# Joining six of seven first-stage MLP products into 512-column matmuls, grouped by size

**Profile.** The page is one execution under the profiler, slowest core; times in us unless marked ns, Lnnn a source line. Parts: engine busy times, 40 slices in busy tenths (PEclk is TensorE's granted clock), DMA queues, the critical chain, the costliest instruction groups (busy, mean ns, idle before and its releaser), DMA issues.

```text
span 1248.0 us, 18840 instructions
## 1 busy us (share of the span) xinstructions
PE 1238.0 (99%) x7158; PEld 1080.1 (87%) x7158; DVE 954.8 (77%) x1232; ACT 768.1 (62%) x1064; POOL 297.0 (24%) x330
## 2 busy tenths in 40 slices
PE   9999999999999999999999999999999999999997
PEld 6788888898898988989898889898889889898896
DVE  6588647599778697798666797567898967869678
ACT  6688755577564575665656645456667647456474
POOL 2343653111221112101141212231221122111220
PEclk9999999999999999999999999999999999999999
DMA  7367567788998989974968588879589899898992
GB/s 243 100 135 164 138 148 195 202 212 195 219 225 219 233 185 217 223 218 114 223 136 197 133 226 180 210 156 232 104 221 244 206 199 224 223 233 201 207 220 98
DMA packets 147978, 238.93 MB, mean 191 GB/s; under 512 B 51104, under 2 KB 72872, under 8 KB 147888
## 3 DMA queue, kind: packets, MB, share of 16 engines
q0 software_dynamic: 32352, 102.79, 43.8%
q1 hardware_dynamic: 115232, 134.60, 34.3%
q10 hardware_dynamic: 304, 0.33, 0.1%
HBM read 127.57 MB, written 2.11 MB: 104 GB/s over the span
## 4 chain that ended last, share of the span: by engine, by line
PE 88%; DVE 5%; ACT 2%; DMA 2%; issue 2%; SPq 0%; POOL 0%; POOLq 0%; DVEq 0%; ACTq 0%
PE banks L1042 21%; PE banks L1421 12%; PE banks L1010 11%; PE banks L969 6%; PE banks L1489 6%; PE banks L1211 5%; PE banks L1002 5%; PE banks L1371 5%; PE banks L1151 4%; PE banks L1005 2%; PE banks L1435 2%; PE banks L1313 2%; PE banks L1178 2%; PE banks L1385 1%; DMA raw_tiles<-raw_tiles 1%
## 5 line engine op out<-in xcount | busy, mean ns | idle before, releaser
L2295 DVE TENSOR_TENSOR w<-raw_tiles,w 128x1024 fp32r<-128x1024 f32 x312 | 371.3, 1221 | 54.6 <-ACT w L1631 54.5
L1631 ACT ACTIVATE w<-raw_tiles 128x1024 fp32r<-128x1024 f32 x312 | 315.1, 1051 | 123.7 <-PE banks L1042 59.7
L1042 PE MATMUL banks<-w,arena_q 128*128 128x512 f32 x1332 | 304.0, 389 | 0.0
L3284 POOL DMA_DIRECT2D raw_tiles<-raw_tiles x176 | 152.3, 907 | 627.9 <-DVE w L2295 392.5
L1042 PEld LDWEIGHTS banks<-w,arena_q 128*128 128x128 f32 x1332 | 249.4, 188 | 51.4
L1421 PE MATMUL banks<-w,h_ops 128*128 128x512 f32 x672 | 154.2, 390 | 0.0
L1421 PEld LDWEIGHTS banks<-w,h_ops 128*128 128x128 f32 x672 | 125.6, 188 | 25.7
L1010 PE MATMUL banks<-h_ops,w 128*128 128x256 f32 x1152 | 140.1, 283 | 0.0
L1010 PEld LDWEIGHTS banks<-h_ops,w 128*128 128x128 f32 x1152 | 139.4, 192 | 0.7
L1002 PE MATMUL banks<-h_ops,w 128*128 128x512 f32 x288 | 102.2, 399 | 0.2 <-DVE arena L2566 0.2
L969 PE MATMUL banks<-h_ops,w 128*128 128x256 f32 x672 | 82.0, 284 | 0.0
(11 more groups left out here) (247 smaller groups left out, 1865.5 us busy)
## 6 DMA issues: line engine op xcount, KB each, us to landing
raw_tiles<-raw_tiles POOLq DMA_DIRECT2D x176, 512.0 KB, 5.5
raw_tiles<-in_ffn_w_in SPq DMA_DIRECT2D x64, 512.0 KB, 6.2
raw_tiles<-in_ffn_w_out SPq DMA_DIRECT2D x64, 512.0 KB, 6.5
raw_tiles<-in_odd_w_in SPq DMA_DIRECT2D x32, 512.0 KB, 5.5
raw_tiles<-in_even_w_in SPq DMA_DIRECT2D x48, 256.0 KB, 3.3
raw_tiles<-in_odd_w_in SPq DMA_DIRECT2D x32, 256.0 KB, 5.1
raw_tiles<-in_odd_w_out SPq DMA_DIRECT2D x16, 512.0 KB, 5.9
raw_tiles<-raw_tiles POOLq DMA_DIRECT2D x20, 256.0 KB, 4.1
```

What stands on the lines that cost most here:

```text
L1042: mm = pe.matmul(bank[first + t][:, :], a_ring[a_slot(g, i)][:, a, k, P * t:P * t + P], w_slots[use_slot(use)][:, b, k, :], start=(starts ...
L1631: nc.scalar.activation(w_flat(use_slot(use), 0, half), raws[tile][:, 1024 * half:1024 * half + 1024], ACT.Copy).then_inc(m_hi, 1)
L2295: nc.vector.tensor_tensor(w_flat(use_slot(use), 1, half), raws[use_tile(key)][:, 1024 * half:1024 * half + 1024], w_flat(use_slot(use), 0, ...
L3284: pool.dma_start(raws[dst][:, part], raws[src][:, part], accum_op=ALU.add).then_inc(t_made[value][half], 16)
```

**Starting point.**

- median of 3 runs: 1249.66 us (1249.24 to 1250.8)
- profiled execution: 1249.76 us, span 1248.0 us
- TensorE matmul busy: 1238.0 us (99%)
- VectorE busy: 954.8 us (77%)
- ScalarE busy: 768.1 us (62%)
- mean granted TensorE clock: 0.999 of full speed

**Computes.**

```python
def _squared_relu_mlp(h, w1, w2):      # w1: 1024 x 4096, w2: 4096 x 1024
    return jnp.square(jax.nn.relu(h @ w1)) @ w2

h = _rms_norm(x, norm_ffn_g[layer])
x = x + _squared_relu_mlp(h, ffn_w_in[layer], ffn_w_out[layer])
```

**Patch.** Products 0, 4 and 6 of the first stage are joined as well; only product 5 keeps three matmuls of 256 columns. In a joined product, for each half b, the eight 512-column matmuls now come in a row, then the eight of 256 columns. The hi·lo and hi·hi halves of a joined product stand in separate columns of PSUM, so each newly joined product needs another addition on VectorE (`wide_cross` for product 0, `wide_x_cross` for 4, `wide_last` for 6), eight more per group; the last product is first copied by ScalarE (`last_copy`) and its relu reads the sum. The order of the weights' splits on both engines changes with that.

```diff
-WIDE = (1, 2, 3)
+WIDE = (0, 1, 2, 3, 4, 6)
...
                     elif i == 3:
+                        pe.wait_ge(cross_added[1], wide_count(g) + b + 1)
+                    elif i == 4:
                         pe.wait_ge(cross_added[0], wide_count(g) + b + 1)
-                    elif i == 4:
-                        pe.wait_ge(part_copied[0], 2 * g + b + 1)
...
+                    columns = [(bank[wide_bank(i, b) + m], P * (2 * b + m)) for m in range(2)]
+                    for dst, c in columns:
                         for k in range(4):
...
                             if i in WIDE:
                                 pe.matmul(dst.rearrange("p (q n) -> p q n", q=2), w_slots[use_slot(use)][:, 0, k, c:c + P],
                                           h_ops[:, H_BLOCK[op], :, k, :],
                                           start=(i < 3 and k == 0), stop=(k == 3), skip_group_check=True)
+                                continue
...
+                    if i in WIDE:
+                        for dst, c in columns:
+                            for k in range(4):
                                 mm = pe.matmul(dst[:, 0:256], w_slots[use_slot(use)][:, 1, k, c:c + P],
                                                h_ops[:, H_BLOCK[op], 0, k, :],
                                                start=False, stop=(k == 3), skip_group_check=True)
...
+            def last_copy(g, b):
+
+                act.wait_ge(p_done, use_done(first_use(g, 6), b))
+                act.wait_ge(a_lo, 7 * g)
+                nc.scalar.activation(hidden_part(0, b, HIGH), wide_part(6, b, LOW), ACT.Copy).then_inc(last_copied, 1)
...
                 operand_hi(g, 0)
                 operand_hi(g, 1)
-                w_hi(stage + 1, 1, 0)
-                relu_last(g, 0)
-                w_hi(stage + 1, 1, 1)
-                relu_last(g, 1)
+                if g % CHUNKS:
+                    last_copy(g, 0)
+                    last_copy(g, 1)
+                    w_hi(stage + 1, 1, 0)
+                    relu_last(g, 0)
+                    relu_last(g, 1)
+                    w_hi(stage + 1, 1, 1)
...
+            def wide_x_cross(g, tokens, b):
...
+                dve.wait_ge(p_done, use_done(first_use(g, 4), b))
+                nc.vector.tensor_tensor(v, v, wide_part(4, b, HIGH), ALU.subtract).then_inc(low_cross if low else high_cross, 1)
...
+            def wide_last(g, b):
+
+                v = hidden_part(0, b, HIGH)
+                dve.wait_ge(last_copied, wide_count(g) + b + 1)
+                nc.vector.tensor_tensor(v, v, wide_part(6, b, HIGH), ALU.add).then_inc(last_sum, 1)
...
                     add_product(g - 1, 6, 0)
                     add_product(g - 1, 6, 1)
+                    w_lo_both(stage, 1)
                     w_lo_both(stage, 2)
-                    w_lo_both(stage, 3)
+                    wide_cross(g, 0, 0)
+                    wide_cross(g, 0, 1)
+                    w_lo(stage, 3, 0)
                     wide_z(g, 0)
                     wide_z_cross(g, 0)
+                    w_lo(stage, 3, 1)
                     wide_z(g, 1)
                     wide_z_cross(g, 1)
...
+                    w_lo(stage, 6, 0)
+                    for b in range(2):
+                        wide_x_cross(g, LOW, b)
+                        wide_x_cross(g, HIGH, b)
+                        wide_x(g, LOW, b)
+                    w_lo(stage, 6, 1)
+                    w_lo(stage + 1, 0, 0)
                     wide_x(g, HIGH, 0)
                     wide_x(g, HIGH, 1)
...
                 hidden_operand_sum(g, S1)
+                if g % CHUNKS:
+                    w_lo(stage + 1, 0, 1)
                 operand_lo(g, 0)
                 operand_lo(g, 1)
-                hidden_operand_sum(g, S2)
-                w_lo_both(stage + 1, 1)
+                if g % CHUNKS:
+                    wide_last(g, 0)
+                    wide_last(g, 1)
+                    w_lo_both(stage + 1, 1)
+                    hidden_operand_sum(g, S2)
...
                     w_lo(stage + 2, 0, 1)
                     add_product(g, 5, 1)
-                    w_lo_both(stage + 2, 1)
```

More of the change, by code:

```diff
@@ L686, in trunk @@
         z_added = sem("z_added")
-        cross_added = [sem(f"cross_added{n}") for n in range(2)]
+        low_cross = sem("low_cross")
+        high_cross = sem("high_cross")
+        last_copied = sem("last_copied")
+        last_sum = sem("last_sum")
+        cross_added = [sem(f"cross_added{n}") for n in range(3)]
         m_square = sem("m_square")
@@ L989, in wide_first_stage @@
                     elif i == 3:
+                        pe.wait_ge(cross_added[1], wide_count(g) + b + 1)
+                    elif i == 4:
                         pe.wait_ge(cross_added[0], wide_count(g) + b + 1)
-                    elif i == 4:
-                        pe.wait_ge(part_copied[0], 2 * g + b + 1)
                     else:
                         pe.wait_ge(h_summed, 6 * g + 2 * (i - 4) + b + 1)
-                    for m in range(2):
-                        dst = bank[wide_bank(i, b) + m]
-                        c = P * (2 * b + m)
+                    columns = [(bank[wide_bank(i, b) + m], P * (2 * b + m)) for m in range(2)]
+                    for dst, c in columns:
                         for k in range(4):
-                            if b == 0 and m == 0 and k % 2 == 0:
+                            if c == 0 and k % 2 == 0:
                                 pe.wait_ge(m_lo, 2 * use + k // 2 + 1)
@@ L1004, in wide_first_stage @@
                                           start=(i < 3 and k == 0), stop=(k == 3), skip_group_check=True)
+                                continue
+                            for n, (p, q) in enumerate(PASSES):
+                                mm = pe.matmul(dst[:, 0:256], w_slots[use_slot(use)][:, p, k, c:c + P],
+                                               h_ops[:, H_BLOCK[op], q, k, :],
+                                               start=False, stop=(k == 3 and n == 2), skip_group_check=True)
+                    if i in WIDE:
+                        for dst, c in columns:
+                            for k in range(4):
                                 mm = pe.matmul(dst[:, 0:256], w_slots[use_slot(use)][:, 1, k, c:c + P],
@@ L1007, in wide_first_stage @@
                                                start=False, stop=(k == 3), skip_group_check=True)
[L1008 to L1013, removed]
                     mm.then_inc(p_done, 1)
@@ L1687, in relu_last @@
             def relu_last(g, b):
+                if g % CHUNKS:
+                    act.wait_ge(last_sum, wide_count(g) + b + 1)
+                    v = hidden_part(0, b, HIGH)
+                    nc.scalar.activation(v, v, ACT.Relu).then_inc(last_relu, 1)
+                    return
                 act.wait_ge(p_done, use_done(first_use(g, 6), b))
[L1690 to L1693, removed]
+                act.wait_ge(hs_lo, 8 * (g // CHUNKS) + 4)
+                nc.scalar.activation(hidden_part(0, b, HIGH), pair_of(FIRST_X, b), ACT.Relu).then_inc(last_relu, 1)
             def square(g, n):
@@ L1741, in mlp @@
                     w_hi_both(stage, 3)
-                    w_hi(stage, 4, 0)
+                    w_hi_both(stage, 4)
+                    part_copy(g, 1, 0)
                     relu(g, 0)
-                    w_hi(stage, 4, 1)
-                    part_copy(g, 1, 0)
                     square(g, 0)
@@ L1758, in mlp @@
                 operand_hi(g, 1)
-                w_hi(stage + 1, 1, 0)
-                relu_last(g, 0)
-                w_hi(stage + 1, 1, 1)
-                relu_last(g, 1)
+                if g % CHUNKS:
[5 more added lines that the diff above has]
+                    w_hi(stage + 1, 1, 1)
+                else:
+                    w_hi(stage + 1, 1, 0)
+                    relu_last(g, 0)
+                    w_hi(stage + 1, 1, 1)
+                    relu_last(g, 1)
                 square(g, 3)
@@ L2562, in wide_cross @@
             def wide_cross(g, n, b):
-                v = hidden_part(1, b, (HIGH, LOW)[n])
-                dve.wait_ge(part_copied[n + 1], 2 * g + b + 1)
-                nc.vector.tensor_tensor(v, v, wide_part(n + 2, b, HIGH), ALU.add).then_inc(cross_added[n], 1)
+                i, (j, tokens) = (0, 2, 3)[n], ((0, LOW), (1, HIGH), (1, LOW))[n]
+                v = hidden_part(j, b, tokens)
+                dve.wait_ge(part_copied[n], 2 * g + b + 1)
+                nc.vector.tensor_tensor(v, v, wide_part(i, b, HIGH), ALU.add).then_inc(cross_added[n], 1)
             def wide_z(g, b):
                 v = hidden_part(0, b, LOW)
-                dve.wait_ge(part_copied[0], 2 * g + b + 1)
+                dve.wait_ge(cross_added[0], wide_count(g) + b + 1)
                 dve.wait_ge(p_done, use_done(first_use(g, 1), b))
@@ L2579, in wide_z_cross @@
                 nc.vector.tensor_tensor(v, v, wide_part(1, b, HIGH), ALU.add).then_inc(h_summed, 1)
```

(20 more changed lines are left out.)

**Outcome.** The edit hardly moved the run time (+0.27%).

The changed kernel takes 1253.22 us (median of 10, 1252.33 to 1254.37) against 1249.74 us before: ratio 1.0027, 95% interval 1.0019 to 1.0036. It is slower by 3.5 us. Its profiled execution took 1252.33 us, span 1250.5 us (before 1248.0).

What follows compares the result with a forecast made beforehand. TensorE was taken to set the time: cheaper joined products save about 1.0 us a group, 6 us over six groups, less some 1.3 us for small waits, giving 1245 us, between 1241.5 and 1249.5.

Steps and rivals of the forecast that it cites:

- TensorE's pace: Joined products, eight matmuls of a size in a row: 5.55 us each, saving about 1.0 us a group, 6 us over six.
- The allowance for waits: Over the whole kernel, some 1.3 us in all taken off the saving for small waits.
- the operand parts of the second stage: VectorE's parts after the first operand's low part come about 1.7 us later than before, with their margin mostly used.
- the strongest way to a slower time: Last sums and late weight half hold the second stage up 1.7 us a group, 10 us against 6: 1254 us; slower 0.09.

**Why the prediction was wrong.**

The prediction was 1245 us, faster; the kernel takes 1253.2 us, 3.5 us more than before.

**TensorE's pace: right.** The prediction took 5.55 us for a joined product whose matmuls stand in rows of eight of a size. The trace shows 5.58 us, against 5.68 us joined and taken in turn and 5.76 us separate. The first stage of the group shown fell from 40.07 to 39.33 us, 0.74 us, where about 1.0 us was forecast; over six groups that is 4.4 us in place of 6, or 3.25 us once waits of 1.15 us before product 3 are taken off. So the work removed from TensorE was there, somewhat smaller than forecast.

**The allowance for waits: wrong, and the step that failed.** The prediction saw that the operand parts of the second stage, from the second on, would come some 1.7 us later against TensorE with their margin mostly used, and then took off only "some 1.3 us in all for small waits". The trace has 6.7 us of them. In the group shown VectorE's first addition of product 4 in the second stage had 1.0 us of slack before the change and is now 0.5 us late, and that of product 5, which had 0.5 us, follows late too. TensorE waits for the former in all six groups and for the latter in five. The second stage of the group shown grew from 38.11 to 39.11 us, over all groups by 5.7 us, more than the 3.25 us that the first stages gave. The prediction itself had named this path as the strongest way to a slower time (second stages held up by the last sums and a late weight half, 1254 us) and gave a slower kernel a chance of 0.09. That its 1254 us lies near the measured time is in part luck: it sets 10 us lost against 6 saved, where the trace has 5.7 against 3.25.

**The main cause of the measured outcome** is the order in VectorE's queue in the second stage, met by work that comes late into it: TensorE waits for the additions of products 4 and 5, which stand behind halves of weights that TensorE needs only later. It is shown by moving these additions ahead of those halves and nothing else: the second stage of the group shown fell from 39.11 to 38.20 us, and the waits for both additions went in every group but one.

**What makes that queue late** the prediction sought on VectorE alone, in the last product's two sums and the late weight half. Its sum has no term for the two copies that ScalarE makes before those sums. The size came near, 1.53 us measured for the third operand against 1.7 us forecast, but by another way: 1.36 us of it stand on ScalarE already, where the two copies take 1.23 us. Without the two sums, copies kept, the kernel took 1253.2 us, unchanged, and the second stage 39.04 us; so the sums by themselves are not the cause. Two things each suffice. One is the join of the last product as a whole, with the two copies and two sums between its matmuls and the third operand of the second stage; the other is the weight half that was moved to the end of the first stage, because a weight sum by DMA and, behind it, ScalarE's next split hang on it. With the late half alone the second stage took 39.49 us (with the last relu put back behind a weight half, as before the change), with the copies and sums alone 39.06 us, with neither 38.36 us. That the copies weigh more than the sums is read from the trace and was not shown by a run of its own.

**A second limit that the prediction did not see.** With only the additions moved, the second stage was repaired and the kernel still took 1254.1 us: TensorE then lost up to 1.94 us before product 3 of the first stage, because ScalarE's copy of the product before stood behind a weight half that waited 2.87 us for its weight sum. The kernel before was near this limit as well: with its three joined products grouped by size, which gives the same faster pace, and nothing else, it still took 1249.5 us. With the additions and these copies both moved ahead, and nothing left out, the kernel took 1247.33 us, 0.9981 (0.9972 to 0.9990) of the time before. So the forecast gain of about 5 us came out to 2.3 us, and only after two reorderings that the change does not have. What is left of the difference includes 0.15 us at the start of each second stage and 0.9 us before the last product of the last group of the first layer, whose order was not altered; these weren't tried. Nor was the move of the copies alone, with the additions left where the change has them.

The Trainium skill's page "TensorE: Matmul & The Clock Gate" says under "Architectural detail" that ScalarE and VectorE take their queues strictly in order. The trace agrees: the copy that could start 14.1 us into the stage ran 16.6 us into it, behind the split that waited 2.87 us for its DMA.

**What to carry to other kernels.**

When the engine that sets the time is 99% busy, write down for each buffer it waits on how much slack the producer has, before making that engine faster; here slacks of 1.0 and 0.5 us, of two additions in a queue that was busy without gaps, decided the sign. Count what a change adds to every engine on the way to that buffer, not only to the busiest one: here two copies on ScalarE, 62% busy, were left out of the sum. In an in-order queue put what the bound engine needs next ahead of work that may itself wait for a DMA. And if taking one suspect away changes nothing, take two away together before acquitting it: two sufficient causes hide each other.

**What the runs showed of the hardware beyond what was expected.**

A wait of TensorE costs more than its length. In the changed kernel, after each of its waits before product 5 or 6 of the second stage and product 3 of the first, the first two matmuls of 512 columns start 335 to 341 ns apart in place of 227. So some 0.11 us is lost on top, and a wait of 0.45 us costs 0.56 us.

Size order matters a little: a 512 and a 256 taken in turn need 355 ns in most of the trace before, in rows of eight 2.79 us for eight of each, 349 ns.

The Trainium skill's page "TensorE: Matmul & The Clock Gate" gives, under "Back-to-back issue gap", about 216 ns for 512 columns at the full clock as the gap of an isolated matmul (by its formula an estimate of 109 ns for 256), and about 131 ns for 512 columns in a stream where each matmul has its own weight load. These runs have 227 and 120 ns, each with a weight load of its own, at a granted clock of 1.00; neither figure fits, and the measurement decides.
